# Two PSUM banks used in turn, and the attention accumulators finished jointly or in mid-row

### What does this kernel compute?

```python
for l in range(DEPTH):
    h = h + 0.5 * mod[:, 0, 2] * _swiglu(n, ffn_w_in[l, 0], ffn_w_out[l, 0])
    ...
    y_a = _nsa(q, kv[:, :, 0], kv[:, :, 1], kv[:, :, 2], kv[:, :, 3], kv[:, :, 4], kv[:, :, 5],
               nsa_gates, cmp_pe[l], cmp_w1[l], cmp_w2[l])
    y_b = _gmlp(zuv, gm_ln_g[l], gm_ln_b[l], gm_ws[l], gm_bs[l])
    merged = jax.nn.sigmoid(zga) * (y_a @ proj_a[l]) + jax.nn.sigmoid(zgb) * (y_b @ proj_b[l])
    ...
# in _nsa, for every query block of 128 and each of the 2 key groups:
p_c = jax.nn.softmax(jnp.where(m_c, s_c, NEG), axis=-1) * m_c          # compressed keys
o_cmp = jnp.einsum('bsghn,bngd->bsghd', p_c.astype(vc.dtype), vc)
imp = jnp.einsum('bsgn,nj->bsgj', jnp.sum(p_c, axis=3), overlap)      # chooses 16 blocks of 64 keys
...
o = g[..., 0:1] * o_cmp + g[..., 1:2] * o_sel + g[..., 2:3] * o_win
```

### What does the change do?

Banks 6 and 7 are taken in turn by all their users, where compressed scores and values and the penalties had bank 6 and the transposed rows and the fill units bank 7. Accumulators swap banks (selected in 4, near keys in 5). In rows 0 to 7 one reciprocal, one gate product and one scaling work on both accumulators together; from row 8 on the near-key accumulator is finished behind its last step, and only the selected one at the end of the row. At the start of attention the compressed scores of row 1 move behind the last spatial product, the first exponentials and the first edge mask move ahead into the spatial part, the gates' last scaling too, and the compressed scores of row 2 go from step 0 to step 1.

```diff
+        rdacc = sb("rdacc", [128, 8], F32)
+        cfacc = sb("cfacc", [128, 8], F32)
...
                         on.wait_ge(*point("vones", l))
                         cmp_scores(l, 0)
-                        cmp_scores(l, 1)
                         scores(l, 0)
                         scores(l, 1)
                     if tq + 2 < 16:
...
                                        start=True, stop=True)
                     ins.then_inc(*done("pe_done", ("filled", "sv", l, tq)))
+                cmp_scores(l, 1)
...
             def cmp_scores(l, a):
                 qt, g = divmod(a, 2)
                 ncq = min(NCMP, 8 * qt + 7)
-                b = bank(7 if a == 1 else 6, "cs", l, a)
+                b = bank((6, 7), "cs", l, a)
...
-                b = bank(7 if a == 1 else 6, "cv", l, a)
+                b = bank((6, 7), "cv", l, a)
                 on.wait_ge(*point("ce", l, a))
...
             def penalties(l, a):
-                b = bank(6, "sp", l, a)
+                b = bank((6, 7), "sp", l, a)
...
             def back(l, r):
-                b = bank(7, "ya", l, r)
+                b = bank((6, 7), "ya", l, r)
...
                 if first:
-                    bank(4 if br == 2 else 5, "acc", l, r, br)
-                ba = 4 if br == 2 else 5
+                    bank(3 + br, "acc", l, r, br)
+                ba = 3 + br
                 on.wait_ge(*point("p", l, i))
                 for j, kt in enumerate(kts):
...
             def attend(l):
-                fill = itertools.chain(query_units(l, (2, 3), (0, 1), (7,)), merge_units(l, 0, (7,)))
+                fill = itertools.chain(query_units(l, (2, 3), (0, 1), (6, 7)), merge_units(l, 0, (6, 7)))
                 cmp_values(l, 0)
                 cmp_values(l, 1)
                 for i, (r, j, n, br, kts) in enumerate(STEPS):
...
                     if tq == 14:
                         act(gates, gates, AF.Tanh, ("gt", l), scale=0.5)
                         cmp_exp(l, 0)
-                        cmp_exp(l, 1)
+                    if tq == 15:
+                        exps(l, 0)
                     on.wait_ge(*point("vn", l, tq))
                     on.wait_ge(*point("pow", l, tq))
...
                         ugelu(tq % 4, tq // 4 + 1)
+                cmp_exp(l, 1)
+                exps(l, 1)
...
+            def exps(l, i):
+                w = len(STEPS[i][4])
+                on.wait_ge(*point("filled", "s", l, i, w - 1))
+                if i >= 3:
+                    on.wait_ge(*point("pv", l, i - 3))
+                else:
+                    on.wait_ge(*point("ybt", l, 11 if i < 2 else 15))
+                names = [("p", l, i)] + [("drained", "s", l, i, j) for j in range(w)]
+                b = 2 * (i % 2)
+                act(exp_buf(i)[:, 0:w * 512], psum[:, b * 512:(b + w) * 512], AF.Exp, *names, scale=0.125)
+
...
-                        PSB(7, 0, 128, 0, 256).rearrange("p (j t) -> p j t", j=2), AF.Copy, ("drained", "ya", l, r), ("yat", l, r))
...
+                        PSB(bank_of("ya", l, r), 0, 128, 0, 256).rearrange("p (j t) -> p j t", j=2), AF.Copy, ("drained", "ya", l, r), ("yat", l, r))
 
                 fill = itertools.chain(query_units(), merge_units(l, 0))
                 for i, (r, j, n, br, kts) in enumerate(STEPS):
-                    exps(i)
+                    if i >= 2:
+                        exps(l, i)
                     if i - 1 in CS_AT:
                         cmp_exp(l, CS_AT[i - 1])
...
@@ -1027,6 +1033,9 @@
                 for tq in range(16):
                     if tq + 1 < 16:
                         layernorm(tq + 1)
+                    if tq == 14:
+                        on.wait_ge(*point("gt", l))
+                        ts(gates, gates, 0.5, ALU.mult, ("gat", l), s2=0.5, op1=ALU.add)
...
-                    e.tensor_copy(out=queries_of(qt, g)[64:96], in_=PSB(6, 64, 96, 0, 128).unsqueeze(1).broadcast_to([32, 4, 128])).then_inc(
+                    e.tensor_copy(out=queries_of(qt, g)[64:96], in_=PSB(bank_of("sp", l, a), 64, 96, 0, 128).unsqueeze(1).broadcast_to([32, 4, 128])).then_inc(
                         *done("vec_done", ("drained", "sp", l, a), ("qpen", l, a)))
 
+                def branch_out(r, brs):
+
+                    qt, g = divmod(r, 2)
+                    k0, k = brs[0] - 1, len(brs)
+                    acc = psum[:, (4 + k0) * 512:(4 + k0 + k) * 512].rearrange("p (b h c) -> p b h c", b=k, h=4)
+                    rd = rdacc[:].rearrange("p (b h) -> p b h", b=2)[:, k0:k0 + k, :]
+                    cf = cfacc[:].rearrange("p (b h) -> p b h", b=2)[:, k0:k0 + k, :]
+                    gate = gates[:, qt, :].rearrange("p (g h b) -> p g b h", g=2, h=4)[:, g, k0 + 1:k0 + 1 + k, :]
+                    tmp = brs_tmp[:, k0:k0 + k, :, :]
+                    for br in brs:
+                        on.wait_ge(*point("filled", "acc", l, r, br))
+                    e.reciprocal(out=rd.unsqueeze(3), in_=acc[:, :, :, 64:65]).then_inc(*done("vec_done", ("ard", l, r, k0)))
+                    on.wait_ge(*point("ard", l, r, k0))
+                    tt(cf, gate, rd, ALU.mult, ("acf", l, r, k0))
+                    on.wait_ge(*point("acf", l, r, k0))
+                    if r:
+                        on.wait_ge(*point("yab", l, r - 1))
+                    tt(tmp, acc[:, :, :, 0:64], cf.unsqueeze(3).broadcast_to([128, k, 4, 64]), ALU.mult,
+                       *[("drained", "acc", l, r, br) for br in brs])
+
                 def acc_out(r):
-                    qt, g = divmod(r, 2)
-                    acc = {br: PS(4 if br == 2 else 5).rearrange("p (h c) -> p h c", h=4) for br in (2, 1)}
-                    for br in (2, 1):
-                        on.wait_ge(*point("filled", "acc", l, r, br))
-                        e.reciprocal(out=rden[br][:].unsqueeze(2), in_=acc[br][:, :, 64:65]).then_inc(*done("vec_done", ("ard", l, r, br)))
-                    for br in (2, 1):
-                        on.wait_ge(*point("ard", l, r, br))
-                        tt(coef[br][:].unsqueeze(2), gate_of(qt, g, br), rden[br][:].unsqueeze(2), ALU.mult, ("acf", l, r, br))
-                    for br in (2, 1):
-                        on.wait_ge(*point("acf", l, r, br))
-                        tt(br_tmp(br), acc[br][:, :, 0:64], coef[br][:].unsqueeze(2).broadcast_to([128, 4, 64]), ALU.mult,
-                           ("drained", "acc", l, r, br))
-                    on.wait_ge(*point("drained", "acc", l, r, 2))
+                    branch_out(r, (1, 2) if r < 8 else (1,))
+                    on.wait_ge(*point("drained", "acc", l, r, 1))
                     tt(yatok(r), yatok(r), br_tmp(2), ALU.add, ("yas", l, r))
                     on.wait_ge(*point("yas", l, r))
                     if r >= 2:
@@ -1103,8 +1121,6 @@
                     tt(yab[:, r % 2, :].rearrange("p (h d) -> p h d", h=4), yatok(r), br_tmp(1), ALU.add, ("yab", l, r))
 
                 fill = itertools.chain(query_units(l, (2, 3), (0, 1)), merge_units(l, 0))
-                on.wait_ge(*point("gt", l))
-                ts(gates, gates, 0.5, ALU.mult, ("gat", l), s2=0.5, op1=ALU.add)
                 on.wait_ge(*point("gat", l))
                 cmp_out(0)
                 cmp_out(1)
...
@@ -1115,6 +1131,8 @@
                         pen_out(SP_AT[i])
                     if i in FILL:
                         next(fill)
+                    if r >= 8 and br == 2 and kts[-1] == r // 2:
+                        branch_out(r, (2,))
                     if j == n - 1:
                         acc_out(r)
...
+                    if tq == 14:
+                        edge(l, 0)
+
+            def edge(l, a):
+                qt = a // 2
+                ncq = min(NCMP, 8 * qt + 7)
+                on.wait_ge(*point("drained", "cs", l, a))
+                if a:
+                    on.wait_ge(*point("filled", "cv", l, a - 1))
+                e.affine_select(out=eb[0:ncq, :].rearrange("p (h t) -> p h t", h=4), in_=ea[0:ncq, :].rearrange("p (h t) -> p h t", h=4),
+                                pattern=[[0, 4], [1, 128]], compare_op=ALU.is_ge, fill=0.0,
+                                base=128 * qt - 31, channel_multiplier=-16).then_inc(*done("pool_done", ("ce", l, a)))
...
-                edge(0)
-                edge(1)
+                edge(l, 1)
...
+        brs_tmp = hb(V0 + 9856 + 4 * KB, 2 * KB, F32).rearrange("p (b h d) -> p b h d", b=2, h=4)
...
-        CS_AT = {ROW_AT[r]: r + 2 for r in range(30)}
+        CS_AT = {max(1, ROW_AT[r]): r + 2 for r in range(30)}
```

More of the change, by code:

```diff
@@ L1265, in gmlp @@
                         *done("pool_done", ("pow", l, tq)))
-            def attend(l):
[L1268 to L1276, removed]
-                edge(0)
-                edge(1)
+                    if tq == 14:
[9 more added lines that the diff above has]
+                                base=128 * qt - 31, channel_multiplier=-16).then_inc(*done("pool_done", ("ce", l, a)))
+            def attend(l):
```

(3 more changed lines are left out.)

### Where does the old version spend its time?

One profiled execution on the slowest core, in us unless ns is written; L12 is line 12 of the kernel. 1 busy time (PEld: TensorE's weight loads), 2 busy tenths in 40 slices (PEclk: granted clock), 3 DMA queues, 4 the chain that ended last, 5 costly groups with the idle time before them and its releaser, 6 DMA issues.

```text
span 3275.1 us, 50656 instructions; the slowest of 8 cores (3260.5 to 3275.1 us)
## 1 busy us (share of the span) xinstructions
PE 3064.3 (94%) x18596; PEld 1473.1 (45%) x18596; DVE 1341.7 (41%) x2804; ACT 1145.7 (35%) x1719; POOL 238.0 (7%) x370
## 2 busy tenths in 40 slices
PE   3899999888898999999999999999788899999998
PEld 1344444434444444444444444454344444444443
DVE  2332316466554442322253232356655435332325
ACT  3301015247666641110161101353576654401013
POOL 1000001021000000000000000011110000000000
PEclk8999999889999999999999999999899999999999
DMA  9436265502112553352523512170031144422202
GB/s 209 65 60 98 46 97 145 120 1 53 46 27 59 111 90 53 66 88 46 96 39 65 84 26 52 65 176 27 17 70 33 27 123 72 71 46 39 39 7 103
DMA packets 55759, 225.77 MB, mean 69 GB/s; under 512 B 9696, under 2 KB 16032, under 8 KB 50080
## 3 DMA queue, kind: packets, MB, share of 16 engines
q0 software_dynamic: 37472, 152.80, 28.3%
q1 hardware_dynamic: 18048, 69.74, 6.5%
HBM read 341.73 MB, written 25.17 MB: 112 GB/s over the span
## 4 chain that ended last, share of the span: by engine, by line
PE 87%; DVE 5%; issue 3%; ACT 2%; DMA 2%; DVEq 0%; POOL 0%; ACTq 0%; POOLq 0%; SPq 0%
PE ps L270 77%; PE ps L520 4%; PE ps L537 2%; ACT arena L642 2%; PE ps L303 1%; DVE arena L859 1%; DMA hs<-hT 1%; DMA arena<-ada_w 1%; DVE hT L859 1%; PE ps L523 1%; PE ps L289 1%; DVE arena L869 1%; DVE hT L869 0%; DVE imp L869 0%; ACT nT L642 0%
## 5 line engine op out<-in xcount | busy, mean ns | idle before, releaser
L270 PE MATMUL ps<-nT,arena 128*128 128x512 bf16 x7424 | 1661.4, 382 | 70.8 <-ACT nT L642 25.3
L642 ACT ACTIVATE arena<-ps 128x512 f32<-128x512 f32 (+8 forms) x1112 | 777.9, 731 | 1773.8 <-PE ps L270 1597.3
L270 PEld LDWEIGHTS ps<-nT,arena 128*128 128x128 bf16 x7424 | 721.7, 98 | 939.1 <-issue 105.0
L270 PE MATMUL ps<-arena 128*128 128x512 bf16 (+1 forms) x3840 | 814.3, 369 | 6.3 <-DVE hT L869 4.4
L859 DVE TENSOR_TENSOR arena<-arena,ps 128x512 bf16<-128x512 f32 x352 | 242.0, 687 | 974.9 <-PE ps L270 954.6
L270 PEld LDWEIGHTS ps<-arena 128*128 128x128 bf16 (+1 forms) x3840 | 363.4, 98 | 419.3 <-issue 8.6
L869 DVE SCALAR_TENSOR_TENSOR hT<-ps,der,hT 128x512 f32<-128x512 f32 x448 | 336.2, 750 | 368.7 <-PE ps L270 368.2
L537 PEld LDWEIGHTS ps<-hT,arena 128*128 128x128 bf16 x3296 | 160.8, 98 | 126.3 <-issue 29.4
L537 PE MATMUL ps<-hT,arena 128*128 128x65 bf16 x3296 | 176.1, 194 | 9.1 <-DVE hT L859 9.0
L520 PE MATMUL ps<-arena,hT 128*128 128x512 bf16 x560 | 175.6, 379 | 0.5
L642 ACT ACTIVATE nT<-arena,modT,der 128x512 bf16<-128x512 f32 x192 | 145.7, 804 | 34.0 <-DVE arena L859 33.5
(11 more groups left out here) (98 smaller groups left out, 1293.5 us busy)
## 6 DMA issues: line engine op xcount, KB each, us to landing
arena<-ffn_w_in POOLq DMA_DIRECT2D x88, 512.0 KB, 6.3
arena<-mixw POOLq DMA_DIRECT2D x80, 512.0 KB, 7.1
arena<-ada_w POOLq DMA_DIRECT2D x72, 512.0 KB, 7.8
arena<-ffn_w_out POOLq DMA_DIRECT2D x8, 2048.0 KB, 19.7
hs<-hT SPq DMA_DIRECT2D x8, 2048.0 KB, 9.0
hT<-hs SPq DMA_DIRECT2D x8, 2048.0 KB, 11.6
hT<-x SPq DMA_DIRECT2D x4, 2048.0 KB, 22.5
arena<-c_rope SPq DMA_DIRECT2D x16, 512.0 KB, 6.0
```

What stands on the lines that cost most here:

```text
L270: ins = e.matmul(out, lhsT=lhsT, rhs=rhs, start=(i == 0), stop=(i == len(pairs) - 1))
L642: e.activation(out=out, in_=in_, func=func, **kw).then_inc(*done("act_done", *names))
```

### What were the times without the change?

| | |
|---|---|
| time, median of 3 | 3279.57 us (3277.87 to 3521.02) |
| profiled execution | 3277.06 us, span of its slowest core 3275.1 us |
| cores | 3260.5 to 3275.1 us |
| busy | PE 3064.3 us (94%), DVE 1341.7 (41%), ACT 1145.7 (35%), POOL 238.0 (7%) |
| chain that ended last | PE 87%, DVE 5%, issue 3%, ACT 2%, DMA 2% |
| attention's value products (L537), first and last start | 720.9 to 2678.2 us over both layers |

### What was predicted before the run?

TensorE was taken to bound the kernel, also in attention. Terms 5.7 + 4 + 5 + 3 = 17.7 us a layer, cut to 13, gave 26 us for two layers: 3253 us expected, from 3232 to 3275.

### Did it help?

Change in run time: +2.1%.

The changed kernel takes 3353.25 us (median; 3350.41 us at best), where the kernel before took 3279.91 us in the same comparison: a ratio of 1.021, with a 95% interval of 1.0161 to 1.0259. It is slower by about 73 us, and lies outside the range of the prediction. All eight cores lost alike (3332.6 to 3352.1 us, where they had 3260.5 to 3275.1).

The account below looks back on a forecast made before the run.

Parts of the forecast that it names:

- What the turns remove: Attention, banks 6 and 7: of TensorE waits of 8.9, 7.1, 6.5 and 5.7 us a layer, 3, 2, 4 and 5.7 go.
- What the turns add: Fill units in attention may now follow compressed values or scores; only 3 and 2 of 8.9 and 7.1 us taken.
- The way to a slower kernel: Fill unit third on two banks waits for VectorE's output chain: 2 us, ten rows a layer, about 3292 us; slower: 0.02.
- The accumulators: First value products' waits, 4.6 us: about 1.5 us gained from row 8, 1.5 us lost in rows 0 to 7, cancelling.
- The start: Start of attention: ScalarE's 3.08 us wait for GpSimd's mask and TensorE's 2.00 us leave the path; 3 us taken.
- Three quarters of the sum: Of 17.7 us a layer, 13 us taken, as some turns into waits for ScalarE's exponentials.

### Why was the prediction wrong?

The prediction was a gain of 26 us, from 3279 to 3253 us; the kernel lost 73 us and took 3353.25.

The main cause is two parts of the change that meet in one place. With banks 6 and 7 in turn, a fill unit (a query projection or a piece of the merge) in each of rows 16 to 29 takes the bank that holds the compressed values, and waits until VectorE has read them out. And the near-key accumulator, now finished in mid-row, puts about 1 us of VectorE's work ahead of just that reading. Neither makes the loss alone. The turns by themselves took 3294 us (ratio 1.0018; 17 us more in executions with no core at a lowered clock). The whole change with the near-key accumulator moved behind the compressed output, by one condition, had a ratio of 1.0032 and took 3277 to 3283 us in such executions. The changed kernel with the old order of the banks had its cores at 3279 to 3289 us, some 10 us more than before. Turns and accumulators together, without the new start of attention, took 3351.3 us (1.0198). So of the 73 us some 45, an estimate from 17 and 10, are there only when both are. TensorE's 14 waits a layer for that reading were 26.1 us with the turns alone, 39.4 us with both, and 27.6 us with the accumulator moved behind.

The larger part of the price is not the waiting but the clock behind it. With TensorE standing 2.8 us on average, 3.6 at most, in each of these rows, its granted clock fell to a mean of 0.91 in 840 to 1140 us, from 0.99, and four matmuls of a fill unit took 1.87 us instead of 1.02. When TensorE was given eight matmuls a row to do in the wait, 224 in all, whose results nobody reads, the clock went back to 0.99 and the kernel from 3353 to 3303 us, though the fill units started no earlier. So by this run about 50 of the 73 us are clock, and some 23 are the waits less what the change gained. TensorE's busy time, 42 us longer for the same matmuls, with 31 us more of standing, divides the loss nearly alike. The clock has two levels, 1.2 and 2.4 GHz, and the lower one came behind the waits: it was granted for most of 945 to 948 us (a mean of 0.60), right after a wait of 2.20 us. By the Trainium skill, page "TensorE: Matmul & The Clock Gate", Part 1, section "What's actually happening", "the default state is throttled, and activity releases the throttle"; the trace agrees, as added activity alone brought 0.91 to 0.99.

Point by point:

- *What the turns remove.* The prediction took 14.7 us a layer from four waits of 28.2 us for a bank. Right in kind and too careful: of the 28.2 us only 1.9 were left with the turns alone.
- *What the turns add.* The prediction discounted its gain by saying that a fill unit may now follow the compressed values, but gave this no term of its own. This is the step that failed. The waits behind the compressed values came to 26.1 + 9.8 us a layer with the turns alone, 2.0 of them there before, which already outweighs the 26.3 us removed by 7.6 us a layer; with the accumulators they came to 39.4 + 11.1 us. The order could have been counted from the program: in one step of a row the compressed values and the transposed row take the two banks one after the other, so whichever unit comes next must follow the compressed values. Adding only this wait to the kernel before cost about 45 us (ratio 1.0147, 1.0064 to 1.023).
- *The way to a slower kernel.* The prediction named this wait as its strongest rival, in ten rows of each layer at 2 us each, 40 us, and by it a time of about 3292 us (3279 + 40 - 26 is 3293). The rival has the right place, and is too small. It is 14 rows at 2.8 us, 78 us for both layers (39.4 + 38.9), and the clock was left out of the price altogether, though the profile before shows it falling to 0.71 in 700 to 720 us, where TensorE was busy 11.21 of 20 us.
- *The accumulators.* The prediction asked only when the near-key bank comes free and called gain and loss even, at nothing. For the bank this was near: the waits of the first value products went from 4.6 to 3.8 us. But it did not ask what stands behind the three operations in VectorE's order, and here it failed a second time: that place in the order made the difference between 3277 to 3283 us and 3353. The Trainium skill, page "TensorE: Matmul & The Clock Gate", section "Architectural detail: the array is 16× 32×32, not 1× 128×128", says that VectorE and ScalarE work strictly first in, first out; the trace agrees: the first operation on the compressed values starts at 943.35 us, behind the scaling that began at 943.01, though their product was written from 942.19 on.
- *The start.* 3 us a layer were forecast, and 2.7 us are seen in layer 0 up to the first query projection. In the whole kernel no gain shows: with the old start it took 3351.3 us.
- *Three quarters of the sum.* The prediction met new waits by taking a quarter off its gains. Such a share can't turn a gain into a loss; a new wait in every row needs a term of its own.

Open is what the accumulators and the start do with the old banks. Cores at the usual clock stood at 3279 to 3289 us, against 3255 to 3277 for the kernel before. There the fill units waited 15.5 us in layer 0 for VectorE's reading of the fill unit ahead, where it was 8.9; that this is the difference is likely from its size, and was not shown.

### What carries over to other kernels?

When buffers are pooled, write down who follows whom in the new order, and price each follower by the reader of the buffer it inherits: a short producer that used to follow a quick reader may now follow the slowest chain, in every row. Work moved earlier on an engine that is half idle is still in front of something; look up what, and whether another engine waits for that. And where TensorE is busy nearly all the time, a wait in every row is to be priced with the clock that it may take away, which with 2.8 us a row cost about 50 us here, where the waits less the gains cost 23. Matmuls whose results nobody reads were cheaper here than standing.

### What did the runs show of the hardware that was not expected?

Adding work made the kernel faster: 224 matmuls of 512 columns that nothing reads, placed where TensorE stood waiting for VectorE, took 50 us off 3353 us, with the granted clock of the stretch at 0.99 instead of 0.91. And the clock did not fall in proportion to the waits: with 14 waits of 1.9 us a layer on average, from banks in turn alone, the clock of the stretch was 0.96 to 0.98 over the cores and the kernel 17 us slower, and with 2.6 to 2.8 us each, in the changed kernel, it was 0.91 to 0.93 and the kernel 73 us slower.
